# GpSimd's subtraction in pieces of 512 columns, and the differential attention's output turned one head later

### What is the reference?

```python
def diff_attention(q, k, v, lam, lambda_init, subln_g):
    # q,k: [B,S,H,2,d]; v: [B,S,H,2d]
    def block(i):
        t0 = i * Q_BLOCK
        qb = lax.dynamic_slice_in_dim(q, t0, Q_BLOCK, axis=1)
        q_pos = t0 + jnp.arange(Q_BLOCK)
        causal = key_pos[None, :] <= q_pos[:, None]
        logits = jnp.einsum('bqhcd,bshcd->bhcqs', qb, k).astype(jnp.float32) * scale
        logits = jnp.where(causal[None, None, None], logits, NEG)
        p = jax.nn.softmax(logits, axis=-1)
        a = p[:, :, 0] - lam * p[:, :, 1]
        return jnp.einsum('bhqs,bshe->bqhe', a.astype(v.dtype), v)
    out = lax.map(block, jnp.arange(seq // Q_BLOCK))
    out = out.transpose(1, 0, 2, 3, 4).reshape(bsz, seq, C_HEADS, C_V_DIM)
    out = rms_norm(out, subln_g) * (1.0 - lambda_init)
    return out.reshape(bsz, seq, C_WIDTH)
```

### What does the change do?

A chunk's rest is computed in pieces of at most 512 columns, each an instruction of its own; the last one gives the signal. In the differential attention the two multiplications, the turn and the copy of tile i stand behind the values of tile i+1's first head (of the last tile: at the end), and the three extra steps behind each tile's fourth head are gone on all engines. GpSimd's root stays behind the fourth head. Two waits come with it: VectorE's first use of the picked keys' mask waits for the instruction that wrote it, and ScalarE waits for its own last instruction at the end of the differential attention.

```diff
@@ pool_splits
-            G.e.tensor_tensor(p.low[:, i, 0:n], p.raw[:, i, 0:n], p.high[:, i, 0:n].bitcast(F32), ALU.subtract
-                              ).then_inc(*G.give(p.s_wlow))
+            m = -(-n // 512)
+            for part in range(m):
+                x = slice(part * n // m, (part + 1) * n // m)
+                G.e.tensor_tensor(p.low[:, i, x], p.raw[:, i, x], p.high[:, i, x].bitcast(F32), ALU.subtract
+                                  ).then_inc(*(G.give(p.s_wlow) if part == m - 1 else G.step()))
@@ pe_diff2
+    def out_turned(i):
+        u = s.U["diff_out", i] = p.g.next()
+        T.wait_ge(*u.before)
+        T.wait_ge(*s.s_out.at(i + 1))
+        turn(p, T, u, [s.osb[:, b * 128:b * 128 + 128] for b in range(2)]).then_inc(*T.fill(u))
...
-        yield
-        if h < 3:
-            continue
-        yield
-        yield
-        u = s.U["diff_out", i] = p.g.next()
-        T.wait_ge(*u.before)
-        T.wait_ge(*s.s_out.at(i + 1))
-        turn(p, T, u, [s.osb[:, b * 128:b * 128 + 128] for b in range(2)]).then_inc(*T.fill(u))
-        if i < NT - 1:
-            yield
+        if h == 0 and i:
+            out_turned(i - 1)
+        yield
+    yield
+    yield
+    out_turned(NT - 1)
     yield
@@ dve_picked
+        s.K["picked", i] = V.prev
@@ dve_diff2
+    def scaled(i):
+        V.wait_ge(*s.s_sq.at(i + 1))
+        v.tensor_tensor(o3, o3, bc_heads(s.rms4, 64), ALU.mult).then_inc(*V.step())
+        V.own()
+        v.tensor_tensor(o3, o3, bc_over(s.gsub[:, :], 4), ALU.mult).then_inc(*V.give(s.s_out))
...
         yield
+        if h == 0 and i:
+            scaled(i - 1)
         yield
...
-        yield
-        V.wait_ge(*s.s_sq.at(i + 1))
-        v.tensor_tensor(o3, o3, bc_heads(s.rms4, 64), ALU.mult).then_inc(*V.step())
-        V.own()
-        v.tensor_tensor(o3, o3, bc_over(s.gsub[:, :], 4), ALU.mult).then_inc(*V.give(s.s_out))
-        yield
-        if i < NT - 1:
-            yield
+    yield
+    scaled(NT - 1)
+    yield
     yield
@@ dve_attend_scores
+        V.wait_ge(*s.K["picked", i])
@@ act_diff2
+        if h == 0 and i:
+            out_turned(i - 1)
+        yield
     yield
+    yield
+    out_turned(NT - 1)
+    yield
+    A.own()
@@ pool_diff2
-        if h < 3:
-            continue
-        G.wait_ge(*s.K["squares", i])
-        pool_root(p, G, s.rms4, s.rms4, 64.0, 1e-6).then_inc(*G.give(s.s_sq))
-        yield
-        yield
-        if i < NT - 1:
-            yield
+        if h == 3:
+            G.wait_ge(*s.K["squares", i])
+            pool_root(p, G, s.rms4, s.rms4, 64.0, 1e-6).then_inc(*G.give(s.s_sq))
+    yield
+    yield
     yield
```

More of the change, by code:

```diff
@@ L2459, in dve_diff2 @@
 def dve_diff2(p, s, V):
-    v = V.e
+    v, o3 = V.e, split(s.osb[:, :], 64)
     dve_diff_scores(p, s, V, 0)
     yield
+    def scaled(i):
[3 more added lines that the diff above has]
+        v.tensor_tensor(o3, o3, bc_over(s.gsub[:, :], 4), ALU.mult).then_inc(*V.give(s.s_out))
     for n in range(4 * NT):
@@ L2481, in dve_diff2 @@
             continue
-        u, o3 = s.U["diff_o", i], split(s.osb[:, :], 64)
+        u = s.U["diff_o", i]
         v.reciprocal(s.rinv, s.s1[:, 4 * (i % 2):4 * (i % 2) + 4]).then_inc(*V.step())
@@ L2653, in act_diff2, with out_turned @@
     yield
+    def out_turned(i):
+        u = s.U["diff_out", i]
+        A.wait_ge(*u.full)
+        A.e.activation(s.cqT[:, :, i * 128:i * 128 + 128], split(u.x[:, 0:256], 128), ACT.Copy).then_inc(*A.free(u))
     for n in range(4 * NT):
@@ L2661, in act_diff2 @@
             yield
+        if h == 0 and i:
+            out_turned(i - 1)
         yield
-        if h < 3:
-            continue
-        yield
-        yield
-        u = s.U["diff_out", i]
-        A.wait_ge(*u.full)
-        A.e.activation(s.cqT[:, :, i * 128:i * 128 + 128], split(u.x[:, 0:256], 128), ACT.Copy).then_inc(*A.free(u))
-        if i < NT - 1:
-            yield
     yield
+    yield
+    out_turned(NT - 1)
+    yield
+    A.own()
 def act_filler2(p, s, A, flags):
```

### What did one profiled run look like?

One profiled execution on the slowest core, in us unless ns is written; L12 is line 12 of the kernel. 1 busy time (PEld: TensorE's weight loads), 2 busy tenths in 40 slices (PEclk: granted clock), 3 DMA queues, 4 the chain that ended last, 5 costly groups with the idle time before them and its releaser, 6 DMA issues. The chain is left out here.

```text
span 3816.1 us, 50158 instructions
## 1 busy us (share of the span) xinstructions
PE 3545.9 (93%) x21152; PEld 2957.1 (77%) x21152; DVE 1694.5 (44%) x3029; ACT 1101.8 (29%) x2026; POOL 769.4 (20%) x620
## 2 busy tenths in 40 slices
PE   7999888799888979899999999999899998899999
PEld 3898666687667557677999999989877786696789
DVE  4643454551578489515333333335543435113431
ACT  3113223431433332224221212124233322231330
POOL 3211000022211021116211111113411122122351
PEclk9999999999889999999999999999999999999999
DMA  6112211311001112116211111112111111111342
GB/s 219 45 34 61 60 56 52 127 56 51 23 23 37 34 45 67 46 64 207 84 45 45 46 55 45 45 34 79 34 56 53 40 45 35 46 50 50 97 157 100
DMA packets 253573, 242.82 MB, mean 64 GB/s; under 512 B 12946, under 2 KB 202530, under 8 KB 253348
## 3 DMA queue, kind: packets, MB, share of 16 engines
q1 hardware_dynamic: 239524, 214.44, 18.8%
q10 hardware_dynamic: 13824, 25.17, 1.7%
HBM read 201.82 MB, written 37.75 MB: 63 GB/s over the span
## 5 line engine op out<-in xcount | busy, mean ns | idle before, releaser
L357 PE MATMUL pg<-t,t 128*128 128x256 f32 (+2 forms) x9912 | 1892.4, 345 | 73.3 <-ACT t L741 18.2
L357 PEld LDWEIGHTS pg<-t,t 128*128 128x128 f32 (+1 forms) x9912 | 1504.7, 193 | 331.8 <-issue 91.2
L487 POOL TENSOR_TENSOR t<-t,t 128x1024 fp32r<-128x1024 f32 x166 | 397.5, 2404 | 1650.4 <-ACT t L479 1650.2
L357 PE MATMUL pg<-t 128*128 128x256 f32 (+5 forms) x4162 | 696.2, 325 | 11.2 <-ACT t L2681 3.6
L357 PEld LDWEIGHTS pg<-t 128*128 128x128 f32 (+3 forms) x4162 | 586.9, 190 | 93.5 <-issue 18.9
L357 PE MATMUL po<-t 128*128 128x64 f32 (+5 forms) x2694 | 394.2, 296 | 11.6 <-ACT t L1594 4.2
L357 PEld LDWEIGHTS po<-t 128*128 128x128 f32 (+2 forms) x2694 | 364.2, 193 | 52.3 <-issue 21.9
L369 PE MATMUL pg<-t 128*128 128x128 f32 x1160 | 183.2, 288 | 150.3 <-DVE t L2472 22.2
L357 PE MATMUL po<-t,t 128*128 128x512 f32 (+2 forms) x1512 | 299.4, 349 | 2.2 <-DVE t L819 1.3
L369 PEld LDWEIGHTS pg<-t 128*128 128x128 f32 x1160 | 136.7, 146 | 207.3 <-issue 66.6
L357 PEld LDWEIGHTS po<-t,t 128*128 128x128 f32 (+1 forms) x1512 | 235.5, 190 | 44.5 <-issue 7.7
(11 more groups left out here) (386 smaller groups left out, 2639.2 us busy)
## 6 DMA issues: line engine op xcount, KB each, us to landing
t<-in_w_in_dram SPq DMA_DIRECT2D x130, 512.0 KB, 4.2
t<-in_w_ff_dram SPq DMA_DIRECT2D x32, 1024.0 KB, 5.4
gates_between<-t ACTq DMA_DIRECT2D x96, 256.0 KB, 2.2
t<-gates_between SPq DMA_DIRECT2D x96, 256.0 KB, 2.9
t<-in_w_ada_dram SPq DMA_DIRECT2D x12, 1024.0 KB, 11.3
t<-in_tb_dram SPq DMA_DIRECT2D x32, 288.0 KB, 2.7
t<-in_x_dram SPq DMA_DIRECT2D x16, 512.0 KB, 10.1
t<-in_tb_dram SPq DMA_DIRECT2D x32, 256.0 KB, 2.6
```

The source lines that it names most:

```text
L357: ins = T.e.matmul(out, a, b, start=start and i == 0, stop=stop and i == n - 1, skip_group_check=True)
L487: G.e.tensor_tensor(p.low[:, i, 0:n], p.raw[:, i, 0:n], p.high[:, i, 0:n].bitcast(F32), ALU.subtract).then_inc(*G.give(p.s_wlow))
```

### How fast was the old version?

| What | Value |
|---|---|
| time, median of 3 runs | 3837.72 us (3820.22 to 3841.38) |
| time of the profiled execution, its span | 3817.37 us, 3816.1 us |
| PE busy | 3545.9 us (93%) |
| DVE busy | 1694.5 us (44%) |
| ACT busy | 1101.8 us (29%) |
| POOL busy | 769.4 us (20%) |
| differential attention, first and last combined weights (L2472) | 968.6 and 1404.0 us |
| granted TensorE clock, 1040 to 1120 us and 1200 to 1280 us | 0.77 and 0.98 |

### What did the forecast say?

TensorE, busy for 93% of the span, was taken to bound the kernel. 3837.7 - 6 (output's move, net) - 5 (cut) = 3827 us, lowered to 3824 because the median might lie high; range 3806 to 3842.

### Faster or slower?

New time over old: 0.9912, so faster.

The changed kernel took 3798.7 us (median of 4 runs, 3792.7 to 3800.94) against 3836.93 us of the kernel before (median of 4 runs, 3820.22 to 3841.38): a ratio of 0.9912 with a 95% interval of 0.9892 to 0.9932. It is faster, and it lies under the forecast range. By the ratio the gain is 34 us (26 to 41), by the two medians 38. The profiled execution took 3800.15 us.

The account below looks back on a forecast made before the run.

Parts of the forecast that it names:

- only the time in which TensorE waits can be won: Whole kernel: TensorE is busy for 93% of the span, so only its waiting time can be won.
- the output's move: Block 2's differential attention: output turned behind the next tile's first head; nearly all of 11.5 us goes, net 6 us won.
- the cut: GpSimd's 128x1024 subtraction at half the length: longest hold of VectorE from 2.4 to about 1.2 us, say 5 us back.
- a way to lose time: Block 2's tile boundaries: late first weights lose 10 us, or more with a lower clock: 3848 to 3858 us.
- one square on VectorE: Beside GpSimd's subtraction: 1.43 us against 0.55 on average, ending just behind it; VectorE seems held until GpSimd's instruction ends.
- The forecast of 3 to 8 us of waiting: Whole path: of the waits for VectorE, 3 to 8 us come back with the subtraction cut, say 5.
- The wait for the output: Block 2's differential attention: TensorE's 5 waits for a tile's scaled output, 11.5 us, nearly all expected to go.
- The price at the combined weights: Block 2's tile boundaries: next tile's first weights lose cover, 0.5 to 1 us at each of 7, some 5 us given back.
- The three missing steps: Block 2's tile boundaries: three steps of foreign matmuls leave and run later; lost cover costs some 5 us.
- The base: Start of the sum, 3837.7 us; the profiled execution took only 3817, so the forecast went from 3827 to 3824.

Follow-up runs that it names:

- second profile of before: The kernel before with no line changed, run again for another profile: measured 3826.92 us, span 3825.7.

### Why the time fell by more than was forecast

The time fell for two reasons. TensorE waited less, by 9.8 or 11.5 us in the whole kernel (253.6 us of idle time, against 263.4 and 265.1 in the two profiles of before), and it lost less to the lower clock, by 3.2 or 13.3 us (90.3 against 93.5 and 103.6). The rest of the 17.6 or 27.4 us between the profiles, 4.7 or 2.7 us, came off the matmuls' own time, and no run says from what. Each part of the change was also run alone: GpSimd's subtraction in pieces took 0.35% off (interval 0.2 to 0.5%), the turned output 0.36% (0.2 to 0.5%). The forecast had the direction of both right and both too small: 5 and 6 us against 13 and 14 us by the ratios (11 and 13.5 by the medians).

**The step that failed.** The prediction held that only the time in which TensorE waits can be won, and added up waits alone: 6 us for the output's move, 5 for the cut, 11 in all. The waits came out at that size, 9.8 or 11.5 us. The step that failed is to put the rest, above all the clock, at nothing; the clock stood there only as a way to lose time. Half of the time at the lower clock is 124.2 us on average over 44 later runs of the kernel before, and 112.9 us over the 4 runs of the changed kernel: 11 us less (standard errors 1.2 and 2.4), as much as was forecast for all. That the clock gave this is measured. Why it stood higher with the change is not shown.

**The cut.** The prediction read from one square on VectorE (1.43 us in place of 0.55, ending just behind GpSimd) that VectorE is held until GpSimd's instruction ends. This was right and is now shown by length: one VectorE instruction on 8 columns, six times in each kernel, took 1.90, 0.80 and 0.24 us beside GpSimd pieces of 1024, 512 and 256 columns, ending 0.03 us behind the piece each time, and 0.17 us where GpSimd was idle. VectorE's total busy time fell by 19 us with the cut alone (1694.5 to 1675.5). The Trainium skill, SBUF — State Buffer, section "SBUF: two separate sides", has a rule: VectorE and GpSimd share a pair of ports that is locked for a whole instruction, and whoever comes second is blocked altogether, where VectorE reads two inputs from SBUF or runs in a mode with two ports. The trace agrees in the length of the block, with 1.90 and 0.80 us; which of the two conditions this instruction meets, with its one input from SBUF, no row shows.

The forecast of 3 to 8 us of waiting was right in size too: with the cut alone TensorE was idle for 256.9 us, 6.5 or 8.2 us less than before. In block 1 it brought nothing: 957.0 and 957.6 us up to the start of block 2's attentions, with 91.9 and 92.2 us of idle time. Block 2's attentions gave 2.8 to 3.8 us of idle time. In block 3 held instructions stand in the chain that TensorE waits for, once per weight chunk: a stretch of 1000 matmuls there went from 210.5 us in the second profile of before to 204.8 us, 4.9 us of it idle time, and with pieces of 256 columns to 197.4 us, 7.4 us of it idle time and 6.4 us the clock's. What the cut brought beyond the waits is in part the clock's: half of the low time was 119.4 us over 12 runs, 5 us less than before, which is within twice its error and so not certain.

**The wait for the output.** It went from 11.5 to 1.9 us, as forecast. The price at the combined weights was put at 5 us; with the move and the missing steps alone it was 7.1 us (22.2 to 29.3), and in the whole change 5.2 us (to 27.4), where the cut takes some back (22.2 to 19.5 us on its own). The net came out as forecast, 5.2 or 6.9 us less idle time in the kernel against 6, but in part by luck: with the turned output alone, 13 us less waiting for the gates' copies (18.7 to 5.5) and 11 us more in the second attention stood in no sum.

**The three missing steps.** The prediction counted them as a loss, foreign matmuls that no longer cover a wait. That isn't what they did. With the output moved, the three steps kept and the subtraction uncut, the kernel took 1.0038 of the time before; with the steps gone as well, 0.9964: 28 us less. The steps gone without the move gave 1.0015, with TensorE waiting for the scaled output at each of 8 tiles, 41.9 us in all. So the steps can only go with the move, and the move pays only with the steps gone.

The difference of 28 us isn't in the waits. TensorE is idle for 257.2 us with the steps kept and 258.2 us with them gone, and most of the weights' price, 4.4 of 7.1 us, is there with the steps kept too (26.6 against 22.2 us). It is the clock: in the two profiles, 22.8 us apart, 117.2 against 94.1 us are lost to it. Over ten runs each, half the low time is 144.7 against 123.5 us; no run with the steps kept had a mean granted clock over 0.965 and none without them one under 0.966. Besides, with the steps gone more of the low time falls on waits, where it costs nothing (57.6 against 45.5 us). The span less half the low time is 8 us shorter for the move with the steps kept than before; 20 us more at the clock ate that. What in the steps brings the clock down isn't known.

Which wait comes where does depend on the steps: TensorE waited 18.7 and 18.7 us for ScalarE's copies of the gates with them and 6.2 and 5.5 us without. The program's count offers a reason. A gate's product takes 8 steps on TensorE, a head of the attention 4 steps, and two steps of the projections go with one of the attention, so one head and one gate product last equally long. Three further steps at a tile's end shift them by 6 of 8, and in the program's one order for ScalarE the copy can then fall behind the two exponentials of a head. That is argued from the counts; no other shift was tried.

**The base.** The forecast took 3 us off the median of before because one execution was faster. Over 27 later runs the kernel before had a median of 3823 us, over 17 more 3827, against 3837 in the first four. So part of the distance of 38 us is that these first runs lay high: by the runs of the single parts, 27 us is the likelier size. The changed kernel has only its first four runs.

### What carries over to other kernels?

Where GpSimd streams long instructions beside a VectorE on the critical path, look for VectorE instructions that last several times their usual time and end with GpSimd's; cutting GpSimd's work costs it some time (397.5 to 430.2 us here for pieces of half the length) and frees VectorE sooner. In a fixed schedule of interleaved streams, an added or dropped step shifts every later meeting of the streams, and the waits that move may belong to a stream that nobody touched: add up all waits of the stage before one is called the cause, and run the move and the changed number of steps apart. A wait that is taken away can be eaten by the clock, so idle time and time lost at the lower clock are to be read side by side, the clock over many runs and not from one profile.

### What did the runs show of the hardware that was not expected?

The clock can fall and stay down with TensorE almost always at work. In one profile of the unchanged kernel it stood at 1.2 GHz for 37.5 us from 1249.8 us on, with TensorE busy for 37.98 of the 40 us from 1240 on; before it fell, TensorE had idled for 1.60 us up to 1237 and 1.33 us up to 1249. In the other profile of the same kernel it idled for 1.60 and 1.34 us at the same two places (up to 1239 and 1251), and the clock stayed at 2.4 GHz but for 3.4 us. A low stretch of the same 37.5 us stands in the profiles of the cut at 512 alone (from 1247.1 us) and of the move with the steps kept (from 1251.2 us), and in none of the other five. Such a fall is some 10 us of this kernel's time, near to what either part of the change brought.

A VectorE instruction of 8 columns takes 1.90 us when it meets a long GpSimd instruction, 0.24 us when it meets a quarter of it, and 0.17 us when GpSimd is idle. Its size says nothing of what it costs.
